# PSUM banks, DMA order and engine order in the local-attention head pairs of a two-layer encoder

## The diff under test

In pairs 4 to 6 the scores stay in banks 0 and 1 in every step, bank 2 becomes a second bank for the strips, bank 3 one for the second batch of turned values. Pair 7 keeps four score banks and may overwrite them one step later than before; its strips except k = 1 also alternate. A quarter turn of the strips' order begins earlier in pair 3, since the last step of pair 2 now does 24 instead of 16 products of a strip. GpSimd makes the lower parts of the next pair ahead of the merge, and the weight strips are issued ahead of the second load of a merge and of its store. In pair 7 ScalarE takes both exponentials of the next step ahead of the rounded part of this one. A small spread in the feed-forward block moves by half a product.

```diff
@@ -441,9 +441,8 @@
                   ([(1, 3, 0, 8)], [(1, 3, 8, 24)]), ([(1, 4, 0, 12)], [(1, 4, 12, 24)]),
                   ([(1, 0, 0, 4)], [(1, 0, 4, 8)]), ([(1, 0, 8, 16)], [(1, 0, 16, 24)])]
 
-    FILLS_TURN = [([(1, 2, 16, 20)], [(1, 2, 20, 24)])]
-    FILLS_TURN += [([(1, k, a, a + 6 + u)], [(1, k, a + 6 + u, a + 12)]) for k in (3, 4, 5) for a, u in ((0, 3), (12, 0))]
-    FILLS_TURN += [([(1, 0, 0, 12)], [(1, 0, 12, 24)])]
+    FILLS_TURN = [([(1, k, a, a + 6 + u)], [(1, k, a + 6 + u, a + 12)])
+                  for k in (3, 4, 5, 0) for a, u in ((0, 3), (12, 0))]
     FILLS_B = [([(0, 1, 12, 18)], [(0, 1, 18, 24)]), ([(1, 2, 0, 14)], [(1, 2, 14, 24)]),
                ([(1, 3, 0, 6)], [(1, 3, 6, 12)]), ([(1, 3, 12, 24)], [(1, 4, 0, 12)]),
                ([(1, 4, 12, 18)], [(1, 4, 18, 24)]), ([(1, 5, 0, 14)], [(1, 5, 14, 24)]),
@@ -453,7 +452,7 @@
 
         parts = FILLS_AB[n] if P < 3 else FILLS_TURN[n] if P == 3 else FILLS_B[n] if P < 8 else FILLS_LATE[n]
         if P == 2 and n == NQ - 1:
-            return [parts[0], [(2, 2, 0, 16)]]
+            return [parts[0], [(2, 2, 0, 24)]]
         if P == 4 and n == 0:
             return [[(0, 1, 0, 12)], [(0, 1, 12, 24)]]
         if P == 8 and n == 0:
@@ -463,7 +462,7 @@
 
     START_AB, MID_AB = {1: 0, 2: 1, 5: 3, 6: 4}, {3: 2, 7: 5}
     START_OWN, START_NEXT = {0: 0, 1: 1, 2: 5}, {4: 2, 5: 3, 6: 4}
-    START_TURN, START_B, MID_B = {1: 2, 3: 3, 5: 4, 7: 5}, {2: 2, 5: 4, 6: 5}, {3: 3, 7: 0}
+    START_TURN, START_B, MID_B = {0: 2, 2: 3, 4: 4, 6: 5}, {2: 2, 5: 4, 6: 5}, {3: 3, 7: 0}
 
     def middle(P, n):
 
@@ -481,7 +480,7 @@
 
     def lower_later(P, n):
 
-        return n == 4 if P < 3 else P == 3 and n in (0, 2, 4)
+        return n == 4 if P < 3 else P == 3 and n in (1, 3, 5)
 
     def rounded(P, n):
 
@@ -496,7 +495,9 @@
             return {0: (3, 0, 4)} if P == 7 else {0: (3, 1 - slot, 4), 1: (4, slot, 6), 4: (5, 1 - slot, 8)}
         if P == 15:
             return {1: (3, 0, 5), 3: (4, 1, 6)}
-        return {**({1: (3, 0, 5)} if late(P) else {}), 2: (4, 1, 6), 5: (5, 0, 8)}
+        if P == 3:
+            return {0: (4, 1, 6), 3: (5, 0, 8)}
+        return {1: (3, 0, 5), 2: (4, 1, 6), 5: (5, 0, 8)}
 
     def turned_v(P, n):
 
@@ -536,9 +537,22 @@
             last = (P, n - 1) if n else (P - 1, NQ - 1)
             yield P, n, after, last if g and n % 2 == 0 else None, P % 8 < 7
 
+    def score_bank(P, n, m):
+        return m if 4 <= P < 7 else 2 * (n % 2) + m
+
+    def fill_bank(P, k):
+
+        if P in (5, 6) or P == 7 and k != 1 or P == 4 and k == 1:
+            return STRIPE_BANK if STRIPE_ORDER[k] % 2 else FILL_BANK
+        return FILL_BANK
+
+    def tv_bank(P, b):
+        return PV_BANK if kind_of(P) != "B" or b == 0 else FILL_BANK if P == 7 else VALUE_BANK
+
     def pv_bank(P, n, m):
         return FILL_BANK if P == 7 and m else PV_BANK
 
+    STRIPE_BANK, VALUE_BANK = 2, 3
     SPREAD_BANK = [0, 2] + [T_BANK] * 6
     FIRST_BANKS = [3, 2, 1, 0, 7, 6]
     DIFF_BANKS = {2: 0, 3: 3, 4: 1}
@@ -642,11 +656,12 @@
                     class_stats(P - 1)
                 if 4 <= P < 7:
                     merge_first(P - 4)
-                    merge_second(P - 4)
                 raw(w + ahead + 1, layer)
                 if 4 <= P < 7:
+                    merge_second(P - 4)
+                raw(w + ahead + 2, layer)
+                if 4 <= P < 7:
                     merge_store(P - 4)
-                raw(w + ahead + 2, layer)
                 if P == 6:
                     merge_first(3)
                     e.wait_ge(S["pv_done"], 2 + unit(6, NQ - 1, 1, "B") + 1)
@@ -938,15 +953,16 @@
                 if P >= 8:
                     kq_low(P, 5)
                 if 4 <= P < 7:
+                    for k in range(2, 4):
+                        kq_low(P + 1, k)
                     merge_start(P - 4)
-                    for k in range(2, 4):
+                    for k in range(4, 6):
                         kq_low(P + 1, k)
                 if 4 <= P < 8:
                     merge_rest(P - 4)
-                if P % 8 == 7:
-                    continue
-                for k in range(4 if 4 <= P < 7 else 2, 5 if P >= 8 else 6):
-                    kq_low(P + 1, k)
+                if not 4 <= P < 7 and P % 8 < 7:
+                    for k in range(2, 5 if P >= 8 else 6):
+                        kq_low(P + 1, k)
                 if 1 <= P <= 4:
                     weights_second(P - 1)
 
@@ -1122,7 +1138,7 @@
                 last.then_inc(S["exp_done"], 1)
                 return
             if kind == "B":
-                e.activation(e_tile(kind, m, n)[:, 0:128 * nk], PS[:, 2 * (n % 2) + m, 0:128 * nk], ACT.Exp, scale=-1.0,
+                e.activation(e_tile(kind, m, n)[:, 0:128 * nk], PS[:, score_bank(P, n, m), 0:128 * nk], ACT.Exp, scale=-1.0,
                              bias=ST[:, n % 2, m:m + 1], accum_out=LS[:, P % 2, m, n:n + 1]).then_inc(S["exp_done"], 1)
                 return
             total = ST[:, n % 2, 3:4] if m else L0[:, P - 8, n:n + 1]
@@ -1150,7 +1166,7 @@
             e.wait_ge(S["tv_done"], v_before(P) + b + 1)
             v = v_tiles(P, b)
             k = v.shape[1]
-            src = PS[:, PV_BANK, 0:128 * k]
+            src = PS[:, tv_bank(P, b), 0:128 * k]
             if kind_of(P) == "C":
                 dst, src = v[:, :, 0:128], src.rearrange("p (k d) -> p k d", k=k)
             else:
@@ -1298,6 +1314,10 @@
                     weights_exp(P - 1)
                 if P == 7 and n == 6:
                     w_split(w + 4, 1, 0, ("fill_done", 6 * P + 6))
+                early = P == 7 and after
+                if early:
+                    for m in range(2):
+                        exp(*after, m, "B")
                 if last:
                     y_copy(*last, 0, kind_of(last[0]))
                 hi(P, n, 0, kind)
@@ -1309,14 +1329,14 @@
                 for v in middle(P, n):
                     if v[1] >= 2 and late_scores:
                         kq_high(*v)
-                if after:
+                if after and not early:
                     exp(*after, 0, kind_of(after[0]))
                 for v in middle(P, n):
                     if v[1] >= 2 and not late_scores:
                         kq_high(*v)
                 for v in first:
                     vhi(*v)
-                if after and (kind == "A" or P == 7):
+                if after and kind == "A":
                     exp(*after, 1, kind_of(after[0]))
                 if last:
                     y_copy(*last, 1, kind_of(last[0]))
@@ -1670,12 +1690,12 @@
                                    in1=PS[:, ROW_BANK[h], :], op0=ALU.mult,
                                    op1=ALU.mult).then_inc(S["out_ready"], 1)
 
-        def evac(P, k, bank=FILL_BANK):
+        def evac(P, k, bank=None):
 
             e.wait_ge(S["fill_done"], 6 * P + place_of(P, k) + 1)
             half = k % 2
             c = 512 * half
-            ps = PS[:, bank, :]
+            ps = PS[:, fill_bank(P, k) if bank is None else bank, :]
             r = RSTD[:, c:c + 512]
             if late(P):
                 if k in (0, 1, 5):
@@ -1740,7 +1760,7 @@
                 last.then_inc(S["ttr_done"], 1)
                 return
             c = bias_start(kind, n)
-            s = PS[:, 2 * (n % 2) + m, 0:128 * nk] if kind == "B" else banks(S_BANK[m], 2)[:, 0:128 * nk]
+            s = PS[:, score_bank(P, n, m), 0:128 * nk] if kind == "B" else banks(S_BANK[m], 2)[:, 0:128 * nk]
             e.tensor_tensor_reduce(out=s, in0=s, in1=(table if kind == "C" else table[:, m, :])[:, c:c + 128 * nk],
                                    scale=-1.0 if kind == "B" else 1.0, scalar=3e38, op0=ALU.add, op1=ALU.min,
                                    accum_out=ST[:, n % 2, m:m + 1]).then_inc(S["ttr_done"], 1)
@@ -1933,7 +1953,7 @@
                 w = strip_of(P, 1)
                 first, second = turned_v(P, n)
                 for v in evacuated(P, n):
-                    evac(*v, PV_BANK if v == (8, 0) else FILL_BANK)
+                    evac(*v, PV_BANK if v == (8, 0) else None)
                 for m in range(2):
                     if after:
                         ttr(*after, m)
@@ -2347,8 +2367,11 @@
             slot = slot_of(P, k)
             if a == 0 and bank is None:
 
-                e.wait_ge(S["fill_evac"], 6 * P + place_of(P, k))
-            ps = PS[:, FILL_BANK if bank is None else bank, :]
+                other = P in (5, 6) or P == 7 and k != 1 or P == 4 and k == 1
+                e.wait_ge(S["fill_evac"], 6 * P + place_of(P, k) - (1 if other else 0))
+                if P == 4 and k == 1:
+                    e.wait_ge(S["exp_done"], 1 + 16 * P)
+            ps = PS[:, fill_bank(P, k) if bank is None else bank, :]
             for g in range(a, b):
                 c, part = (g // 3 + 4 * (prep == 2 and h)) % KC, g % 3
                 if h == 0 and g in (0, 12):
@@ -2368,12 +2391,12 @@
```

(15 more changed lines are left out.)

## What the kernel has to compute

```python
def even_mixer(h, w_in, w_out, rpb):
    proj = h @ w_in                       # q, k, v of mixer A and of mixer B, 8 heads of 64 each
    ya = dilated_mixture_attention(qa, ka, va)        # near and strided keys, merged by softmax weights
    yb = neighborhood_attention(qb, kb, vb, rpb)      # 8 x 16 neighbourhood on a 16 x 64 grid
    return concat(ya, yb) @ w_out

x = x + even_mixer(rmsnorm(x, a0_norm), ...)
x = x + swiglu(rmsnorm(x, f0_norm), ...)
x = x + odd_mixer(rmsnorm(x, a1_norm), ...)           # differential attention
x = x + swiglu(rmsnorm(x, f1_norm), ...)
```

## Baseline

| what | us |
|---|---|
| median of 3 executions | 2570.64 |
| lowest, highest | 2565.6, 2570.91 |
| profiled execution, its time | 2565.84 |
| profiled execution, its span | 2563.9 |
| TensorE matmul busy in the span | 2510.9 (98%) |
| VectorE busy | 1755.5 (68%) |
| ScalarE busy | 1156.1 (45%) |
| GpSimd busy | 413.8 (16%) |
| TensorE busy, 320 to 360 us | 29.76 of 40 |
| TensorE busy, 440 to 480 us | 34.83 of 40 |

### One profiled run, no edit

How to read it: one execution, slowest core, us unless ns; L and a number is a source line. 1 busy time by engine, 2 the same in 40 slices (tenths; PEclk the granted TensorE clock), 3 DMA queues, 4 the chain that set the end, 5 groups by cost and what they waited for, 6 DMA issues and landing times.

```text
span 2563.9 us, 34993 instructions
## 1 busy us (share of the span) xinstructions
PE 2510.9 (98%) x12931; PEld 2068.9 (81%) x12931; DVE 1755.5 (68%) x2647; ACT 1156.1 (45%) x2016; POOL 413.8 (16%) x320
## 2 busy tenths in 40 slices
PE   9999989899999999999999999999999999999998
PEld 7888767778888888888888888888888888888887
DVE  6555545565788888765577777777657878877655
ACT  6555534443433333444455555456434333334444
POOL 1000022310133333200010000000001332332001
PEclk9999999999999999999999999999999999999999
DMA  3222134642344444776411111112233444447754
GB/s 128 61 61 73 38 86 104 157 166 103 133 168 160 162 152 158 281 251 203 147 45 49 44 46 49 49 49 79 107 110 117 167 177 156 145 171 257 238 192 146
DMA packets 189171, 332.38 MB, mean 130 GB/s; under 512 B 59728, under 2 KB 67792, under 8 KB 180816
## 3 DMA queue, kind: packets, MB, share of 16 engines
q1 hardware_dynamic: 154208, 320.62, 36.9%
q10 hardware_dynamic: 34800, 9.60, 1.7%
HBM read 238.24 MB, written 91.91 MB: 129 GB/s over the span
## 4 chain that ended last, share of the span: by engine, by line
PE 92%; DVE 2%; issue 2%; ACT 2%; DMA 1%; SPq 1%; POOL 1%; ACTq 0%; POOLq 0%; DVEq 0%
PE PS L2362 20%; PE PS L2280 18%; PE PS L2281 18%; PE PS L2282 18%; PE PS L2523 4%; PE PS L2455 4%; PE PS L2479 3%; PE PS L2471 1%; PE PS L2429 1%; PE PS L2500 1%; PE PS L2376 1%; PE PS L2504 1%; DVE WS L1585 1%; PE PS L2288 0%; PE PS L2419 0%
## 5 line engine op out<-in xcount | busy, mean ns | idle before, releaser
L2362 PE MATMUL PS<-HH,WS 128*128 128x512 f32 x1536 | 519.8, 405 | 24.5 <-DVE FS L1709 14.1
L2362 PEld LDWEIGHTS PS<-HH,WS 128*128 128x128 f32 x1536 | 287.5, 190 | 84.7 <-DVE FS L1709 15.0
L2362 PE MATMUL PS<-HL,WS 128*128 128x512 f32 x768 | 303.3, 395 | 0.0
L2081 DVE TENSOR_TENSOR SPLIT<-RAWI,SPLIT 128x1024 fp32r<-128x1024 f32 x154 | 195.4, 1271 | 149.2 <-ACT SPLIT L1434 148.7
L1434 ACT ACTIVATE SPLIT<-RAWI 128x1024 fp32r<-128x1024 f32 x154 | 162.9, 1060 | 205.3 <-PE PS L2282 155.8
L2280 PE MATMUL PS<-TH,WS 128*128 128x512 f32 x640 | 249.0, 389 | 0.0
L2281 PE MATMUL PS<-TL,WS 128*128 128x512 f32 x640 | 249.0, 389 | 0.0
L2282 PE MATMUL PS<-TH,WS 128*128 128x512 f32 x640 | 249.0, 389 | 0.0
L2280 PE MATMUL PS<-SPLIT 128*128 128x512 f32 x616 | 240.2, 390 | 0.0
L2282 PE MATMUL PS<-SPLIT 128*128 128x512 f32 x616 | 239.7, 389 | 0.0
L2281 PE MATMUL PS<-SPLIT 128*128 128x512 f32 x616 | 239.7, 389 | 0.0
(11 more groups left out here) (274 smaller groups left out, 4967.0 us busy)
## 6 DMA issues: line engine op xcount, KB each, us to landing
WR<-wstrips SPq DMA_DIRECT2D x224, 256.0 KB, 2.7
RAWI<-ab_scratch SPq DMA_DIRECT2D x154, 256.0 KB, 4.0
ab_scratch<-SIL SPq DMA_DIRECT2D x132, 256.0 KB, 2.0
WD<-wdown SPq DMA_DIRECT2D x22, 1024.0 KB, 6.8
wd_scratch<-WD SPq DMA_DIRECT2D x22, 1024.0 KB, 3.9
RAWI<-wd_scratch SPq DMA_DIRECT2D x88, 256.0 KB, 3.2
UR<-wstrips SPq DMA_DIRECT2D x80, 256.0 KB, 3.1
RAWI<-wdown SPq DMA_DIRECT2D x66, 256.0 KB, 3.7
```

What stands on the lines that cost most here:

```text
L2081: e.tensor_tensor(SPLIT[m % 6][:, 1], RAWI[:, m % 4], f(SPLIT[m % 6][:, 0]), ALU.subtract).then_inc(S["ilo"], 1)
L2362: last = e.matmul(ps, wt, xt, start=g == 0, stop=g == 23)
```

## Measured

The edit saved 1.1% of the run time.

The changed kernel takes 2539.01 us (median of 4 executions, 2536.43 to 2539.43) against 2568.12 us (4 executions) before: a ratio of 0.9886, 95% interval 0.9868 to 0.9903, or 29 us less. The forecast was 2558 us with a range of 2550 to 2567 us, so the direction held and the size did not.

The account below looks back on a forecast made before the run. TensorE, busy 98% of the span, was taken as the bound, so only its idle stretches could be won. Gains of 8 + 2 + 5 = 15 us, less 2 us, gave 2558 us, range 2550 to 2567 us.

Parts of the forecast that it names:

- the late strip: Pair 4: issuing a weight strip ahead of GpSimd's merge wait removes the whole 8.23 us TensorE gap, 8 us gained.
- the clock: Behind the pair 4 gap TensorE restarts at a slower clock for about 4.5 us; some 2 us come back.
- the small waits: Local pairs: remaining waits on emptied strips, 5.9 us, and turned values, 5.3 us; half counted, 5 us gained.
- the score banks: Scores no longer alternate between banks in pairs 4 to 6; 2 us of the gain given back.
- the strongest way to the other side: Pairs 4 to 6: 23 steps each wait 0.8 us for second exponential, 18 us lost, about 2574 us; slower by over 0.2%: 0.06.

## Afterwards

### Why the direction was right and the size wrong

The main cause of the measured 29 us is that TensorE almost stopped waiting in head pairs 3 to 6. Its waits over 0.25 us there fell from 25.7 to 2.7 us, 23.0 us in all, and the granted clock of pairs 3 and 4 rose from 0.95 and 0.92 to 1.00, which over 64 and 67 us is another 8.6 us (an estimate from these shares; by its rows TensorE is busy 8.3 us less in the four pairs). The two make 31.6 us; the four pairs became 30.9 us shorter. Of the 25.7 us, 8.2 us were the gap behind a late weight strip, 5.1 us lay in pair 3 and 12.4 us were small waits in pairs 4 to 6.

The forecast gain was 13 us: 8 for the late strip, 2 for the clock, 5 for the small waits, less 2 for the score banks. The term that was most mis-sized is the one for the small waits.

- The late weight strip. The prediction said that the 8.23 us gap of pair 4 came from a weight strip issued behind a merge, and that it would go. That was right. In the kernel before the strip was issued at 348.49 us, 43.1 us into pair 4; here is the DMA queue of the changed kernel, where it is the weight transfer at 333.01 us, 33.9 us into the pair and ahead of the second load of the merge:

```profile
333.01 0.92 SPq L570 DMA_DIRECT2D WR<-wstrips  x2
340.24 2.14 SPq L607 DMA_DIRECT2D MA<-a_scratch  x2
```

  With the old order of the DMA queue and of GpSimd put back alone, pair 4 took 61.6 instead of 53.4 us. The prediction made this the largest term. With only the new orders put into the kernel before, pair 4 was 6.8 us shorter, but pairs 6 and 7 were 3.5 us longer, and the whole kernel gained nothing measurable (0.9991, 0.9979 to 1.0002). The small waits of a single strip bank had stayed there, and one in pair 6 had grown from 2.12 to 2.50 us.

- The step that failed: "I count half: 5 us" for the small waits on emptied strips and turned values, 11.2 us by the prediction's count (half of it is 5.6 us). The reason given was that the weight split in front of the emptying of a strip is needed by the next strip anyway. Of those 11.2 us only 2.5 us are left, so 8.7 us went and not 5. The same place in pair 5 shows why, first before, then in the changed kernel (start, us, what, [idle before]):

```profile
387.26 0.50 PE L2362 MATMUL PS<-HH,WS 128*128 128x512 f32 x1 [1.30 <-DVE FS L1699]
```

```profile
365.40 1.29 DVE L1605 TENSOR_TENSOR WS<-WR,WS 128x512 fp32r<-128x512 f32 x2 [0.46 <-ACT WS L1036]
366.24 0.47 PE L2385 MATMUL PS<-HH,WS 128*128 128x512 f32 x1 [0.21 <-DVE WS L1605]
366.62 0.68 DVE L1719 TENSOR_TENSOR FS<-PS,RSTD 128x512 f32<-128x512 f32 x1
```

  The next strip does need the split, but its first 12 products need only the first half of it. With a bank of its own it starts behind that half and waits 0.21 us; the second half and the emptying, 0.68 us, run beside it. In the whole changed kernel the waits on the split are 0.5 us, two of up to 0.3 us. With a single strip bank put back the kernel took 15 us more, with the values in their old bank 8 us more (9.6 us between the spans). The first of these is three times the whole term.

- The base of that term was too small. It took the waits of one of three lines that empty a strip, and left out 4.7 and 4.0 us of the other two, here as the kernel before shows them (total us, times, longest):

```profile
PE PS L2362 <- DVE FS L1706: 4.7, 6, 2.5
...
PE PS L2362 <- DVE FS L1699: 4.0, 6, 1.4
```

  Of these 8.7 us, 0.9 us are left. With the other lines counted, 16.5 us of small waits went where the prediction had 5. The earlier turn of pair 3 had no term: one of its waits, 2.29 us, stood among the small ones that were halved, and the other, 2.45 us, among those left out. With the turn put back alone both returned, pair 3 took 62.6 instead of 58.0 us, and the span grew by 5.9 us.

- The clock. The prediction counted 2 us of slow clock, behind the long gap alone, where the granted clocks give about 8.6 us. In the kernel before, the clock also fell behind waits of 2.45 and 2.29 us. The stretches of 4 us around the first of them (length, busy time and count by engine, granted clock of TensorE, DMA share, GB/s):

```profile
268.00:272.00 4.00, 1.66 (x16) 1.20 (x12) 2.52 (x5) 1.82 (x4) 0.00 (x0) 1.00 0.48 75
272.00:276.00 4.00, 3.88 (x14) 3.18 (x15) 2.74 (x11) 2.14 (x6) 1.30 (x1) 0.69 0.39 123
276.00:280.00 4.00, 4.00 (x28) 3.10 (x28) 2.11 (x8) 1.58 (x6) 0.00 (x0) 0.88 0.00 0
```

  The lower level is 0.50, that is 1.2 of 2.4 GHz. The Trainium skill, "TensorE: Matmul & The Clock Gate", Part 1, says that the gate is at half rate or at full, and takes it down when the engine has been idle; the rows agree, stretches in between being mixtures.

- The score banks. The prediction gave 2 us for scores that no longer alternate between banks, and named a loss of 18 us there as the strongest way to the other side. In the changed kernel it was a single wait of 1.3 us in pair 4: both exponentials of a step are nearly always done before the next scores are due. Only with the late strip put back did a score matmul wait longer for them, once, 5.25 us.

- Pair 7 gained nothing. It took 55.2 us before and 56.2 us after; with its early exponentials put back alone the span moved by 0.1 us. Its waits moved from one instruction to another. By the diff its score matmuls wait for the same exponentials as before, except the first, which now waits for those of one step more; nothing was loosened there. What a full repair of pair 7 would be worth was not tried.

The parts do not add up exactly: put back one at a time, they cost by the spans 6.1 (orders), 5.9 (turn), 0.1 (exponentials), 15.2 (strip bank) and 9.6 us (values), 36.9 us together against 29.5 us; by the ratios they cost 48 us against 29 us, each with an error of some 6 us. Part of the surplus is pair 7, which took 2.7 and 5.6 us more in the last two. With the single strip bank that is slow clock alone: the waits of pair 7 were 1.1 us less, its clock 0.83 instead of 0.88. With the values in the old bank its waits were 2.5 us more and its clock was 0.83 too. Why its clock fell further is open.

### What to carry to other kernels

Where the engine that bounds the kernel waits often and briefly for a buffer, a second buffer took away nearly the whole wait here, as long as the work ahead of the release was not itself late. Look for the next thing that would end the wait in the trace and price it, instead of halving. Sum all lines that release the same buffer. And read the granted clock behind every wait, not only behind the longest: here waits of 2.3 to 2.5 us already cost clock.

### What the runs showed of the hardware

- A single wait of 2.3 to 2.5 us of TensorE was enough here to lose the full clock, but not each time. Over the 4 us behind it, 2.45 us gave 0.69 in the kernel before and 0.57 with only the new orders, 2.50 us gave 0.57 and 2.12 us kept 1.00. The same wait of 2.29 us gave 0.61 in the kernel before and kept 1.00 in two others.
- Shorter waits close together did it too: in pair 7 of the kernel before, waits of 1.43 us (to 504.23 us) and 1.55 us (to 506.76 us) came ahead of this stretch at the lower level:

```profile
508.00:512.00 4.00, 3.85 (x19) 3.34 (x20) 2.19 (x6) 1.37 (x4) 1.52 (x2) 0.50 1.02 337
```

- A VectorE subtraction of 128x512 with both operands in SBUF took longer while GpSimd was busy. In the kernel before, two of them took 1.09 and 1.33 us beside GpSimd's merge in pair 4, and 0.69 and 0.68 us in pair 5, when GpSimd did nothing (start, us for both together, what):

```profile
354.71 2.35 DVE L1585 TENSOR_TENSOR WS<-WR,WS 128x512 fp32r<-128x512 f32 x2 [6.07 <-ACT WS L1020]
...
385.32 1.29 DVE L1585 TENSOR_TENSOR WS<-WR,WS 128x512 fp32r<-128x512 f32 x2 [0.45 <-ACT WS L1020]
```

  The Trainium skill, "GPSIMD Engine Reference", section Specifications, says that the engine shares its SBUF interfaces with VectorE, with contention where a VectorE instruction has two SBUF inputs; 1.33 against 0.68 us agrees with it.
